# A decoder trunk on eight cores: transposing h on TensorE instead of by DMA, with two neighbouring changes of order

### Which function is being tuned?

```python
D_MODEL, BATCH, SEQ, DEPTH = 1024, 8, 2048, 4
DEC_BATCH, DEC_SEQ, CHUNK, D_FF = 128, 8, 128, 4096
...
def rmsnorm(x, g):
    xf = x.astype(jnp.float32)
    y = xf * lax.rsqrt(jnp.mean(xf * xf, axis=-1, keepdims=True) + EPS)
    return (y * g.astype(jnp.float32)).astype(x.dtype)


def layernorm(x, g, b):
    xf = x.astype(jnp.float32)
    mu = jnp.mean(xf, axis=-1, keepdims=True)
    xc = xf - mu
    y = xc * lax.rsqrt(jnp.mean(xc * xc, axis=-1, keepdims=True) + EPS)
    return (y * g.astype(jnp.float32) + b.astype(jnp.float32)).astype(x.dtype)
...
def spatial_gating(u, v, w_s, b_s, ln_g, ln_b):
    """u, v: (B, T, WIDTH_B); chunks of CHUNK positions starting at a 128-aligned position.
    Returns u * (tril(W_s[h]) LN(v) + b_s[h]) and the normalised v rows."""
    bsz, t_len, _ = v.shape
    v = layernorm(v, ln_g, ln_b)
    n_chunks = -(-t_len // CHUNK)
    pad = n_chunks * CHUNK - t_len
    vp = jnp.pad(v, ((0, 0), (0, pad), (0, 0))).reshape(bsz, n_chunks, CHUNK, N_SGU_HEADS, SGU_HEAD_DIM)
    mask = jnp.tril(jnp.ones((CHUNK, CHUNK), dtype=bool))
    wm = jnp.where(mask[None], w_s, jnp.zeros((), w_s.dtype))   # (H, CHUNK, CHUNK) causal
    s = jnp.einsum('hts,bnshd->bnthd', wm, vp) + b_s.T[None, None, :, :, None]
    s = s.reshape(bsz, n_chunks * CHUNK, WIDTH_B)[:, :t_len]
    return u * s, v


def layer(x, buf, start_pos, w_in, w_pg, pool_scale, w_s, b_s, ln_g, ln_b,
          w_ba, w_bb, w_out, w_up, w_down, g_pre_mix, g_post_mix, g_pre_ffn, g_post_ffn):
    h = rmsnorm(x, g_pre_mix)
    z = h @ w_in                                                   # (B, T, D_IN)
    c0 = WIDTH_A
    c1 = c0 + WIDTH_B
    c2 = c1 + WIDTH_B
    c3 = c2 + D_MODEL
    a, u, v, ga, gb = z[..., :c0], z[..., c0:c1], z[..., c1:c2], z[..., c2:c3], z[..., c3:]
    ya, new_buf = pool_mixer(a, buf, start_pos, w_pg, pool_scale)
    yb, v_rows = spatial_gating(jax.nn.gelu(u), jax.nn.gelu(v), w_s, b_s, ln_g, ln_b)
    m = jax.nn.sigmoid(ga) * (ya @ w_ba) + jax.nn.sigmoid(gb) * (yb @ w_bb)
    x = x + rmsnorm(m @ w_out, g_post_mix)
    f = jnp.square(jax.nn.relu(rmsnorm(x, g_pre_ffn) @ w_up)) @ w_down
    x = x + rmsnorm(f, g_post_ffn)
    return x, new_buf, v_rows
```

### What was edited?

The transposition of `h` leaves SyncE's queue. TensorE now does it, by 8 matmuls against an identity for each tile, into the PSUM bank that `prep` uses, and ScalarE copies the bank to `hT`. The step `t` in the phase's list of groups comes 2 or 4 steps after the step `h`; `h` itself gets a pitch of one step where the next phase is a mixing phase. The stages of `prep` move from every 6th group of `up`, beginning with the 8th, to every 2nd, beginning with the 2nd; the load of its `bb16` and `wpg` is issued behind the slab `up` 2 instead of `up` 0. In `strassen` VectorE now does the first sums `c11` ahead of the differences `T1` and `S2`.

```diff
--- before.py
+++ after.py
@@ -152,6 +152,16 @@
         "up": 1.3, "sw": 0.0, "dn": 0.6}
 
 
+def h_pitch(q):
+
+    return 2 if is_ffn(q + 1) else 1
+
+
+def t_lag(q):
+
+    return 4 if is_ffn(q) and is_ffn(q + 1) else 2
+
+
 def steps_of(p):
 
     if p == 0:
@@ -161,7 +171,7 @@
         return n + 2 + 5 + 2 * (n - 1) + 4
     if p - 1 >= NPHASE - 3:
         return n + 2 + 3 + 2 * (n - 1) + 1
-    return n + 2 + 6 + 2 * (n - 1) + 4 + 2 * n
+    return n + 2 + 6 + 2 * (n - 1) + 3 + h_pitch(p - 1) * (n - 1) + t_lag(p - 1) + 1
 
 
 def spread(p, count, end=1.0):
@@ -193,7 +203,7 @@
     n = len(ORDER[p])
     out = [None] * n
     if prep_layer(p) is not None:
-        first, pitch = (3, 2) if p == 0 else (8, 6)
+        first, pitch = (3, 2) if p == 0 else (2, 2)
         for k in range(9):
             out[first + pitch * k] = k
     return out
@@ -394,8 +404,6 @@
         dve_sp, dve_ba, dve_bb = sem("dve_sp"), sem("dve_ba"), sem("dve_bb")
         act_hT, dve_hT, dve_aux = sem("act_hT"), sem("dve_hT"), sem("dve_aux")
 
-        hT_in = [sem(f"hT_in{i}") for i in range(17)]
-
         act_sq0, act_ln0, act_rr0 = sem("act_sq0"), sem("act_ln0"), sem("act_rr0")
         act_sq, act_st, act_head, act_tail, act_vs = (
             sem("act_sq"), sem("act_st"), sem("act_head"), sem("act_tail"), sem("act_vs"))
@@ -551,18 +559,13 @@
 
             if serial < 6:
                 e.wait_ge(dve_hT, serial + 1)
-            elif serial < 17:
+            else:
                 e.wait_ge(act_hT, serial - 6 + 1)
-            else:
-                e.wait_ge(hT_in[serial % 17], 16 * (serial // 17))
 
         def htok_free(e, serial):
 
-            old = serial - NH
-            if old >= 17:
-                e.wait_ge(hT_in[old % 17], 16 * (old // 17))
-            elif old >= 0:
-                e.wait_ge(pe_T, old + 1)
+            if serial >= NH:
+                e.wait_ge(pe_T, serial - NH + 1)
 
         def kind0(p):
             return not is_ffn(p)
@@ -577,8 +580,10 @@
                 return 0 if s == n + 1 else None
             if part_name == "rs2":
                 return 0 if not kind0(q) and s == base + 6 + 2 * (n - 1) + 2 else None
+            if part_name == "t":
+                return part(q, s - t_lag(q), "h")
             if part_name == "h" and not kind0(q):
-                first, pitch = base + 6 + 2 * (n - 1) + 3, 2
+                first, pitch = base + 6 + 2 * (n - 1) + 3, h_pitch(q)
             else:
                 first, pitch = base + {"p1": 0, "p2": 3, "st": 6, "h": 5}[part_name], 2
             i, off = divmod(s - first, pitch)
@@ -602,13 +607,16 @@
 
         def tensor_program(pe):
             n_aux = [0]
-            n_auxw = [0]
+            last_T = [0]
 
             def transpose_h(serial):
                 q = serial % NH
-                pv = ps[B_T][:, :].bitcast(BF16).rearrange("p (c t) -> p c t", c=8)
+                pv = ps[B_T if serial < 17 else B_AUX][:, :].bitcast(BF16).rearrange("p (c t) -> p c t", c=8)
                 if serial > 0:
                     hT_wait(pe, serial - 1)
+                if serial >= 17:
+                    pe.wait_ge(dve_aux, n_aux[0])
+                    last_T[0] = serial
                 pe.wait_ge(dve_h, serial + 1)
                 if serial == 0:
                     pe.wait_ge(id16_in, 16)
@@ -621,6 +629,8 @@
 
                 if n_aux[0]:
                     pe.wait_ge(dve_aux, n_aux[0])
+                if last_T[0]:
+                    hT_wait(pe, last_T[0])
                 n_aux[0] += 1
 
             def prep(l, k):
@@ -903,6 +913,10 @@
                             serial = init_part(s, "t")
                             if serial is not None:
                                 transpose_h(serial)
+                        elif makes_h(p - 1):
+                            i = part(p - 1, s, "t")
+                            if i is not None:
+                                transpose_h(h_serial(p - 1, i))
                     if PREP[p][pos] is not None:
                         prep(prep_layer(p), PREP[p][pos])
 
@@ -963,6 +977,9 @@
                     tile = tile_no(q, i)
                     dst = ms[:, tile:tile + 1] if kind0(q) else ssq[:, i:i + 1]
                     act.activation(out=sqj[:, :], in_=oT[:, i, :], func=AF.Square, accum_out=dst).then_inc(act_st, 1)
+                i = part(q, s, "t")
+                if i is not None:
+                    copy_h(h_serial(q, i))
 
             def out_free(p, i):
 
@@ -1475,16 +1492,16 @@
                             v.wait_ge(pe_p1, done + j + 1)
                             v.wait_ge(dve_c11, done - K + j + 1)
                             v.tensor_tensor(out=out(0, j, 0), in0=x_bank(j), in1=out(0, j, 0), op=ALU.add).then_inc(dve_t1, 1)
+                    c11(0)
                     b11, b12 = slab_wait("dn", 4 * c), slab_wait("dn", 4 * c + 2)
                     v.wait_ge(pe_p1, done + K)
                     if odd(p):
                         v.wait_ge(pe_z, 6 * l + 3 * c + 1)
                     v.tensor_tensor(out=b11, in0=b12, in1=b11, op=ALU.subtract).then_inc(dve_T1, 1)
-                    c11(0)
+                    for j in range(1, K):
+                        c11(j)
                     v.wait_ge(dve_S3, made)
                     v.tensor_tensor(out=A11, in0=s1, in1=A11, op=ALU.subtract).then_inc(dve_S2, 1)
-                    for j in range(1, K):
-                        c11(j)
                     if odd(p) and c:
                         odd_tile(0)
                     v.wait_ge(pe_p2, done + K)
@@ -1690,7 +1707,7 @@
                 pool.dma_start(out=slab_view(k), in_=slab_source(k)).then_inc(slab_in[SLOT[k]], 16)
                 if p == 0 and k == 2:
                     pool.dma_start(out=rep16[:], in_=c_rep).then_inc(rep_in, 16)
-                if (p == 0 and k == 3) or (prep_layer(p) and (name, s) == ("up", 0)):
+                if (p == 0 and k == 3) or (prep_layer(p) and (name, s) == ("up", 2)):
                     l = prep_layer(p)
                     if l:
                         pool.wait_ge(pe_aux, prep_aux_count(l - 1) + 4)
@@ -1716,13 +1733,6 @@
             def store_x(q, i):
                 sp.wait_ge(dve_p2, tiles_before(q) + i + 1)
                 sp.dma_start(out=x_dst(tile_no(q, i)), in_=oT[:, i, :]).then_inc(x_out[i], 16)
-
-            def transpose_h(q, i):
-                serial = h_serial(q, i)
-                tile = tile_no(q, i)
-                sp.wait_ge(dve_h, serial + 1)
-                sp.dma_start_transpose(out=hT[:, :, tile * 128:(tile + 1) * 128], in_=htok[serial % NH][:, :]).then_inc(
-                    hT_in[tile], 16)
 
             def rows(half):
 
@@ -1805,11 +1815,6 @@
                         load_x(q, i + NX)
                     elif q + 1 < LAST:
                         load_x(q + 1, i + NX - n)
-                    if makes_h(q) and not is_ffn(q) and i:
-                        transpose_h(q, i - 1)
-                if makes_h(q):
-                    for i in range(n) if is_ffn(q) else (n - 1,):
-                        transpose_h(q, i)
                 if q % 3 == 2:
                     rows(q // 3 + 1)
             for i in range(5):
```

### What does the profiler show before the change?

One profiled execution on the slowest core, in us unless ns is written; L12 is line 12 of the kernel. 1 busy time (PEld: TensorE's weight loads), 2 busy tenths in 40 slices (PEclk: granted clock), 3 DMA queues, 4 the chain that ended last, 5 costly groups with the idle time before them and its releaser, 6 DMA issues.

```text
span 3797.2 us, 62552 instructions; the slowest of 8 cores (3762.6 to 3797.2 us)
## 1 busy us (share of the span) xinstructions
PE 3576.5 (94%) x20825; PEld 2024.9 (53%) x20825; DVE 2210.5 (58%) x4134; ACT 1298.3 (34%) x2617; POOL 320.3 (8%) x374
## 2 busy tenths in 40 slices
PE   6999899998999999999899998999989999999997
PEld 3555554545455565454545556545544555654563
DVE  4654845465665484656565647455657475645564
ACT  3443341413234344142223433413223244342332
POOL 1000000010100000001000000000100000000000
PEclk9999999998999999999999999999999999999999
DMA  9689898989887989898988799999897979997896
GB/s 168 113 146 170 166 168 143 180 121 184 122 151 132 175 170 167 151 182 125 175 139 150 128 168 184 163 143 185 138 166 131 159 131 164 181 185 114 169 162 137
DMA packets 550599, 589.08 MB, mean 155 GB/s; under 512 B 140068, under 2 KB 500948, under 8 KB 550224
## 3 DMA queue, kind: packets, MB, share of 16 engines
q0 software_dynamic: 371232, 379.15, 69.0%
q1 hardware_dynamic: 179056, 205.94, 23.0%
HBM read 858.38 MB, written 75.49 MB: 246 GB/s over the span
## 4 chain that ended last, share of the span: by engine, by line
PE 70%; DMA 11%; DVE 11%; issue 7%; ACT 1%; DVEq 1%; POOL 0%; SPq 0%; ACTq 0%; POOLq 0%
PE ps L881 20%; PE ps L716 19%; PE ps L843 10%; PE ps L872 6%; PE ps L863 5%; DMA wslot<-w_down 4%; PE ps L793 3%; DMA wslot<-w_bb 3%; PE ps L853 3%; PE ps L805 2%; DMA xin<-yp 2%; DMA hT<-htok 2%; DVE ps L1575 1%; DVE oT L1247 1%; DMA wslot<-w_in 1%
## 5 line engine op out<-in xcount | busy, mean ns | idle before, releaser
L881 PE MATMUL ps<-hT,wslot 128*128 128x384 bf16 (+1 forms) x6144 | 963.2, 320 | 3.5 <-ACT R L1121 3.0
L881 PEld LDWEIGHTS ps<-hT,wslot 128*128 128x128 bf16 x6144 | 606.1, 99 | 353.0 <-issue 11.9
L1121 ACT ACTIVATE R<-ps 128x384 bf16<-128x384 f32 (+1 forms) x768 | 358.3, 472 | 777.0 <-PE ps L881 776.9
L716 PE MATMUL ps<-wslot,R 128*128 128x512 bf16 x2704 | 599.2, 382 | 13.5 <-DMA wslot<-w_down 13.5
L843 PE MATMUL ps<-hT,wslot 128*128 128x384 bf16 (+1 forms) x3072 | 533.8, 318 | 8.3 <-DVE R L1584 5.1
L1607 DVE TENSOR_TENSOR R<-R 128x384 bf16<-128x384 bf16 (+1 forms) x768 | 244.3, 343 | 345.7 <-ACT R L1121 344.8
L716 PEld LDWEIGHTS ps<-wslot,R 128*128 128x128 bf16 x2704 | 265.7, 98 | 336.6 <-issue 24.0
L843 PEld LDWEIGHTS ps<-hT,wslot 128*128 128x128 bf16 x3072 | 296.2, 98 | 171.0 <-issue 13.3
L1108 ACT ACTIVATE mixtmp<-ps 128x384 bf16<-128x384 f32 (+1 forms) x384 | 180.7, 473 | 553.4 <-PE ps L843 393.7
L863 PE MATMUL ps<-R,wslot 128*128 128x384 bf16 (+1 forms) x1536 | 267.9, 321 | 11.3 <-DMA wslot<-w_bb 11.3
L813 PE MATMUL ps<-hT,wslot 128*128 128x384 bf16 (+1 forms) x1536 | 265.2, 331 | 14.1 <-DVE R L1584 14.1
(11 more groups left out here) (148 smaller groups left out, 3752.3 us busy)
## 6 DMA issues: line engine op xcount, KB each, us to landing
wslot<-w_in POOLq DMA_DIRECT2D x108, 1024.0 KB, 11.3
wslot<-w_up POOLq DMA_DIRECT2D x96, 1024.0 KB, 14.5
wslot<-w_down POOLq DMA_DIRECT2D x96, 1024.0 KB, 11.1
yp<-oT SPq DMA_DIRECT2D x128, 512.0 KB, 8.8
xin<-yp SPq DMA_DIRECT2D x111, 512.0 KB, 11.0
wslot<-w_bb POOLq DMA_DIRECT2D x24, 1024.0 KB, 15.7
wslot<-w_out POOLq DMA_DIRECT2D x24, 1024.0 KB, 16.5
wslot<-w_ba POOLq DMA_DIRECT2D x12, 1024.0 KB, 9.2
```

The costliest lines, as they stand in the source:

```text
L716: last = pe.matmul(bank[:, 0:512], lhsT=lhs(k), rhs=rhs(k), start=begin and k == 0, stop=k == 7, skip_group_check=not begin)
L881: last = pe.matmul(bank[:, 0:N], lhsT=w[:, k, j % 4 * 128:(j % 4 + 1) * 128], rhs=hT[:, k, t0 + n0:t0 + n0 + N], start=k == 0, stop=k == 7)
L1121: act.activation(out=fT[:, j, n0:n0 + N], in_=bank[:, 0:N], func=AF.Relu).then_inc(act_up, 1)
```

### What were the times without the change?

| | |
|---|---|
| time, median of 3 runs | 3796.89 us (lowest 3789.81) |
| the profiled execution's own time | 3798.28 us |
| its span, slowest core (core 1) | 3797.2 us |
| spans of all cores | 3762.6 to 3797.2 us |
| granted TensorE clock, cores | 0.976 to 0.982 |
| TensorE (PE) busy | 3576.5 us, 94% of the span |
| VectorE (DVE) busy | 2210.5 us, 58% |
| ScalarE (ACT) busy | 1298.3 us, 34% |
| packets of the two large DMA queues, share of 16 engines | 69.0% and 23.0% |

### What happened to the run time?

The edit hardly moved the run time (-0.44%).

| | before | after |
|---|---|---|
| time, median of 16 runs | 3795.59 us | 3778.61 us |
| ratio, with 95% interval | | 0.9956 (0.9941 to 0.9972) |
| span of the profiled execution, slowest core | 3797.2 us | 3779.2 us |
| spans of the eight cores, mean | 3778.6 us | 3761.4 us |
| granted TensorE clock, mean of the eight cores | 0.980 | 0.988 |

The kernel became 0.44% faster, 17 us; 25 us were forecast. Lines of the page of after: the span, the engines, and the queue that had carried the transpositions (179,056 packets, 205.94 MB and 23.0% before; packets, MB, share of the 16 engines' time).

A forecast was written before the change was run, and what follows sets the result against it. The prediction took TensorE, busy 94% of the span and working in order, as the bound. Its terms, +60 +4 -42 -12 -20 -15 = -25 us, gave 3772 us, range 3730 to 3825, with 0.86 for within 2%.

The forecast's parts named there:

- The cost of the transpositions: On TensorE, 119 added tiles of 8 transpositions: 78 us in all, three quarters of it taken, 60 us more.
- New waits of TensorE: TensorE waiting for h or for ScalarE's copy of the transposed tile: 4 us more.
- The feared case: TensorE stands 2 us at each of 21 boundaries for h: about 3870 us; chance 0.04 for slower by over 2%.
- The preparation: TensorE's waits for VectorE inside the spatial preparation, put down to h's ring: 42 of 48 us come back.
- The first sums of down: TensorE's wait of 24.5 us for the first sums of down: about 12 us come back.
- The load on the DMA queues: Waits for slabs of w_down, 13.5 us, and other slabs: perhaps 20 us go as the queues lose the transpositions.
- The mixing phases: Waits in the mixing phases, where VectorE ran late behind h: some 15 us go.

### Why was the prediction right in the sum and partly wrong in the terms?

**The main cause.** The 17 us come from taking the transpositions off the DMA queues. Done alone, with the preparation and the order of the sums left as they were, the move of the transpositions gave a ratio of 0.993 (0.9911 to 0.995); the whole change gave 0.9956 (0.9941 to 0.9972), and 0.995 (0.993 to 0.997) when it was measured a second time. In the mean span of the cores the move alone brought 16.5 us and the whole change 15.9 to 17.1 us. What TensorE paid for 952 more matmuls, some 53 us, and for new waits was less than what it lost before behind the DMA: 36.5 us in the down products of the first two feed-forward blocks, 30 us in up of the third, and 17 us elsewhere (there 83 tiles at 0.447 us are 37.1 us more, and the time rose by 19.6 us).

**The cost of the transpositions: nearly right.** The prediction took 60 us, three quarters of 78. Up of the first feed-forward block, where nothing else changed, grew from 83.3 to 85.5 us, 2.23 us for 5 tiles of 8 transpositions, so 0.447 us a tile, 55.8 ns each, and 53 us for 119 tiles; the granted clock of this stretch was 1.00 in both kernels. The busy time of the line, 74.3 us, counts tails that lie under the next matmuls. The Trainium skill states 55.6 ns from start to start for matmuls of 128 columns at the full clock (TensorE: Matmul & The Clock Gate, section "Wait — 56ns, not 53.3ns?"); the trace agrees.

**New waits of TensorE: the mis-sized step.** The prediction gave 4 us to waits of TensorE for h or for ScalarE's copy. There were six waits for h, one at each boundary from one feed-forward phase to the next, 23.3 us in all on the slowest core, 17.4 us in the mean of the eight. Up of the second feed-forward block grew by 21.9 us, of which 18 tiles at 0.447 us explain 8.0; the other 13.9 us, 4.6 us a phase, are the wait and the slower clock behind it. The waits in up of the third block come on top, some 10 us by the next paragraph, so about 24 us in place of 4. The feared case, a wait at each of 21 boundaries, didn't come: the other fifteen had none. ScalarE's 119 copies, 121.8 us, didn't show.

**The preparation: right in size, wrong in what it was put down to.** The prediction expected 42 us from waits that it put wholly down to the ring of h, and from the earlier place of the preparation. In the three phases that hold the preparation, up lost 22.2 us, and 30.2 us when the 8.0 us of its own transpositions are taken out, with the new wait for h inside. With the preparation moved alone the same stage lost 40.0 us, close to the 42, so the new waits for h ate some 10 us of it. But with the transpositions moved and the preparation left in place, up already lost 17.3 of those 22.2 us. The ring was only half of the wait: in the chain the second gap of before, 9.46 us, goes back to a DMA transposition of 21.01 us, the first, 7.95 us, to a load of x. With 6 buffers of h the second kind vanished, and the first stayed, 28.4 us in all on one core. And moving the preparation alone gained 40.0 us in up and gave 21.8 us back in the down products behind it. There VectorE, still held by DMA transpositions at the end of up, came late to their first sums; but that isn't all, for six buffers, with which VectorE waits for no transposition, gave back 18.3 us in the same place. In both kernels the third slab of w_down landed later there: 19.1 and 18.7 us after its issue, against 9.5 us before.

**The first sums of down: wrong.** The prediction took 12 us from the new order. Done alone it took 8.1 us off the down products of the first two blocks and nothing off the time: 3822.61 and 3824.3 us beside 3820.85. With the transpositions moved and the old order kept, the down products of the first two blocks took 579.9 us, as short as the 581.0 us of the whole change. The row that says TensorE waits for that sum names the last link only; ahead of the sum VectorE forms a difference from a slab of w_down, and stood up to 8.3 us for the slab.

**The load on the DMA queues: under-sized.** The prediction took 20 us from slabs that come earlier. The down products of the first two blocks gained 36.5 us. Six buffers of h, which end VectorE's waits for transpositions but leave the transfers, gained 10.1 of these, so about 26 us are tied to the transfers still being there; in the mean of the eight cores VectorE waited 59.0 us for slabs of w_down before, 88.3 us in that kernel and 5.6 us after the change. The landing times bear this out. The third slab, which VectorE's difference needs, is issued just under 10 us ahead of the down products in all three kernels. In the first and the second block of the first three layers it landed 17.7 and 19.0 us after its issue before, 16.5 and 18.2 us with six buffers, and 10.6 and 10.2 us after the change. The last layer's second block carries no transposition in any kernel; there that slab landed after 12.1 us before and 12.6 after, and the down products took 72.5 and 72.6 us. (Its first block still carries five, the last of them issued earlier than in the other layers, and lost 0.9 us only, 73.5 against 72.6.) How the transfers hold the slabs up inside the DMA engines isn't shown; a kernel that adds idle transfers was not tried. A transposition of 256 KB (128 x 1024 of 2 bytes) took longer to land than a load of 512 KB, 16.9 us against 11.0 in the median (DMA issues of before: count, KB, us to landing):

```profile
xin<-yp SPq DMA_DIRECT2D x111, 512.0 KB, 11.0
...
hT<-htok SPq DMA_TRANSPOSE x119, 16.9
```

The Trainium skill says that transposing DMAs on this chip are as fast as regular ones (Advanced Engine Details and Errata, section "X-Bar Transpose (TRN2)"). The landing times alone can't decide that, for they depend on what else runs at the time, and the quickest transposition landed after 3.1 us. The packets' time speaks against it in this kernel: without the transpositions the queue has 31.2 MB less, and its packets took 13.9% of the 16 engines' time in place of 23.0%. By an estimate from these shares and the spans that is 47 us of engine time a tile, about 180 us a MB, against 48 us a MB for the rest of the queue.

**The mixing phases: right in size, wrong in cause.** The prediction took 15 us from waits in these phases, where VectorE ran late behind h. They gained some 17 us beyond their own transpositions. But with six buffers, where VectorE waits for no transposition, they gained nothing: all that lies outside the stages named so far took 2213.9 us, and 2213.2 us before. So these us came with the transpositions leaving the queue and not with a VectorE that waits less; through which wait isn't shown.

**The clock: left out of the sum.** Behind each gap TensorE ran slower for some us: 48 matmuls took 9.13 us instead of 6.68, at a granted clock of 0.72 in place of 1.00 (1.00 is 2.4 GHz), and the granted clock of that up was 0.89 before and 0.96 after. Over the eight cores it rose from 0.980 to 0.988. Waits won back thus brought more than their length, which paid for part of what the new waits cost.

The sum came within 8 us partly by luck, because the errors were of opposite signs: some 20 us more of new waits and 2 us less from the preparation (taken at the 40.0 us of its move alone), against 7 us less for the transpositions, 4.5 us more from the slabs and sums together and 2.5 us more from the mixing phases.

### What carries over to other kernels?

A wait that names a compute step may belong to the DMA ahead of that step on the same in-order engine: follow the chain one link further before reordering the compute. When two fixes remove the same wait, each alone may give all of the gain and both together no more, so price them as alternatives; here 3 more buffers of the ring gave 0.9932, as much as the whole change, without a single added matmul, though the kernel had the room for them only with two pairs of its matrices laid over each other, so that it no longer computed the same numbers. And a DMA that moves to TensorE costs little in the stream, 0.45 us a tile, but its producer must then be ready at TensorE's place in the program, or an asynchronous delay turns into a stall.

### What was not expected of the hardware?

A DMA transposition of one 256 KB tile is some 1,056 packets: packets under 512 B fell from 140,068 to 14,404 with 119 transpositions gone. It landed after 3.1 us at the quickest, 16.9 us in the median and 25.9 us at most. After a gap of 3.3 us TensorE took 3.53 us in place of 2.34 for the next 16 matmuls, at a granted clock of 0.66 in place of 1.00, so even a short gap costs a third of its length again.
